# Mixing end with mean squares on token columns, decays behind evictions, and memory beside the ring for layer two's first weight pairs

**Profiler page.** The page is one execution under the profiler, slowest core; times in us unless marked ns, Lnnn a source line. Parts: engine busy times, 40 slices in busy tenths (PEclk is TensorE's granted clock), DMA queues, the critical chain, the costliest instruction groups (busy, mean ns, idle before and its releaser), DMA issues.

```text
span 1603.3 us, 24401 instructions
## 1 busy us (share of the span) xinstructions
PE 1551.2 (97%) x10092; PEld 1437.7 (90%) x10092; DVE 902.9 (56%) x1317; ACT 626.7 (39%) x904; POOL 490.6 (31%) x387
## 2 busy tenths in 40 slices
PE   6999999999999999999899999999999999999997
PEld 6999998778659999999899999978776799999996
DVE  4765433568754765543676553245886457564445
ACT  4433333332454533234653333333424454333363
POOL 2554301412102554400345541013321035453011
PEclk9999999999989999999999999999999799999998
DMA  8555455642145455455435544655311446555530
GB/s 234 138 155 140 125 155 128 177 112 63 53 104 137 135 146 144 126 176 172 106 98 142 156 133 142 163 150 139 90 53 34 131 106 172 144 158 146 151 124 34
DMA packets 375794, 208.03 MB, mean 130 GB/s; under 512 B 50426, under 2 KB 372900, under 8 KB 375556
## 3 DMA queue, kind: packets, MB, share of 16 engines
q1 hardware_dynamic: 373732, 199.13, 45.7%
q0 software_dynamic: 1664, 5.54, 1.1%
q10 hardware_dynamic: 288, 1.81, 0.3%
HBM read 199.60 MB, written 6.85 MB: 129 GB/s over the span
## 4 chain that ended last, share of the span: by engine, by line
PE 89%; ACT 5%; DVE 4%; issue 1%; DMA 0%; POOL 0%; SPq 0%; POOLq 0%; DVEq 0%; ACTq 0%
PE ps L1720 19%; PE ps L1721 19%; PE ps L1722 18%; PE ps L1711 4%; PE ps L1838 4%; PE ps L2010 2%; PE ps L1923 2%; PE ps L1686 1%; PE ps L1834 1%; PE ps L1835 1%; PE ps L1836 1%; PE ps L2218 1%; PE ps L2220 1%; PE ps L2222 1%; PE ps L2190 1%
## 5 line engine op out<-in xcount | busy, mean ns | idle before, releaser
L1168 DVE TENSOR_TENSOR slot_lo<-slot,slot_hi 128x2048 fp32r<-128x2048 f32 (+1 forms) x160 | 324.4, 2031 | 204.4 <-ACT slot_hi L859 204.3
L859 ACT ACTIVATE slot_hi<-slot 128x2048 fp32r<-128x2048 f32 (+1 forms) x160 | 272.7, 1705 | 398.6 <-DMA slot<-in_w_f_up 277.5
L1720 PE MATMUL ps<-u_hi,slot_hi 128*128 128x320 f32 x1344 | 419.3, 312 | 0.5 <-DVE slot_lo L1168 0.4
L1721 PE MATMUL ps<-u_lo,slot_hi 128*128 128x320 f32 x1344 | 414.2, 308 | 0.0
L1722 PE MATMUL ps<-u_hi,slot_lo 128*128 128x320 f32 x1344 | 413.4, 308 | 0.0
L725 POOL TENSOR_TENSOR hidden_tmp<-gate_out,up_out 128x320 f32<-128x320 f32 x88 | 225.2, 2559 | 266.7 <-ACT gate_out L924 266.4
L1720 PEld LDWEIGHTS ps<-u_hi,slot_hi 128*128 128x128 f32 x1344 | 252.1, 188 | 1.2 <-issue 1.2
L1722 PEld LDWEIGHTS ps<-u_hi,slot_lo 128*128 128x128 f32 x1344 | 252.4, 188 | 0.0
L1721 PEld LDWEIGHTS ps<-u_lo,slot_hi 128*128 128x128 f32 x1344 | 251.9, 187 | 0.0
L1721 PE MATMUL ps<-hidden_lo,slot_hi 128*128 128x320 f32 x704 | 217.8, 309 | 0.0
L1722 PE MATMUL ps<-hidden_hi,slot_lo 128*128 128x320 f32 x704 | 217.8, 309 | 0.0
(11 more groups left out here) (312 smaller groups left out, 2338.3 us busy)
## 6 DMA issues: line engine op xcount, KB each, us to landing
slot<-in_w_f_gate SPq DMA_DIRECT2D x88, 512.0 KB, 4.0
slot<-in_w_f_up SPq DMA_DIRECT2D x88, 512.0 KB, 5.3
slot<-in_w_f_down SPq DMA_DIRECT2D x64, 704.0 KB, 4.6
slot<-in_w_in SPq DMA_DIRECT2D x16, 1024.0 KB, 5.4
slot<-in_w_in SPq DMA_DIRECT2D x32, 256.0 KB, 4.4
slot<-in_w_ple_gate SPq DMA_DIRECT2D x8, 1024.0 KB, 5.2
state<-in_state_hgrn SPq DMA_DIRECT2D x8, 512.0 KB, 5.9
slot<-in_w_out SPq DMA_DIRECT2D x16, 256.0 KB, 4.1
```

What stands on the lines that cost most here:

```text
L859: act.activation(hi_of(name), slots[SLOT_OF[name]][:, 0:size_of(name)], ACT.Copy).then_inc(*named(hi_ready, *name))
L1168: dve.tensor_tensor(lo_of(name), slots[SLOT_OF[name]][:, 0:size_of(name)], hi_of(name).bitcast(F32), ALU.subtract).then_inc(*named(lo_read ...
L1720: pe.matmul(bank, hi(k), rhs_hi[k], start=(k == 0), stop=False)
L1721: pe.matmul(bank, hi(k), rhs_lo[k], start=False, stop=False)
```

**Timings so far.**

| what | us |
|---|---|
| median of 3 runs | 1609.2 (1609.12 to 1611.67) |
| the profiled execution's own time | 1605.35 |
| its span | 1603.3 |
| TensorE busy (matmul) | 1551.2 (97%) |
| VectorE busy | 902.9 (56%) |
| ScalarE busy | 626.7 (39%) |
| GpSimd busy | 490.6 (31%) |
| eight state decays of one head on ScalarE | 2.44 |

**Reference program.**

```python
def rmsnorm(x, g):
    xf = x.astype(jnp.float32)
    y = xf * lax.rsqrt(jnp.mean(xf * xf, axis=-1, keepdims=True) + EPS)
    return (y * g.astype(jnp.float32)).astype(x.dtype)
...
    S_new = jnp.exp(b_last[:, :, 0, :])[..., None] * S + jnp.einsum(
        'bhsd,bhse->bhde', kc * jnp.exp(b_last - b), vc)
...
    o_hg = rmsnorm(o_hg, hg_norm) * jax.nn.silu(hgate.reshape(B, T, HG_HEADS, HG_VDIM).astype(jnp.float32))
    mix = jnp.concatenate([att, o_hg.reshape(B, T, HG_WIDTH).astype(att.dtype)], axis=-1) @ w_out
    h = h + rmsnorm(mix, n_mix_post)
    h = h + 0.5 * rmsnorm(swiglu(rmsnorm(h, n_f2_pre), w_f2_gate, w_f2_up, w_f2_down), n_f2_post)
    gate = jax.nn.sigmoid(rmsnorm(h, n_ple_pre) @ w_ple_gate)
    h = h + rmsnorm((p_emb.astype(h.dtype) @ w_ple_proj) * gate, n_ple_post)
```

**Change tried.** In the mixing, a head's state decays become a function of their own, called behind the evictions of the turned probabilities (heads 1 and 2) and behind the roots (head 3). The mean squares go to PSUM with tokens on the partitions, one column for each head; ScalarE takes the root of 4 columns in each of three token tiles, VectorE the reciprocal, and products with the identity spread them. The load of the root's table is called for ahead of this. At a layer's end, layer two's first two weight pairs go to two new slots beside the ring, each with its high and low part in memory where the hidden activations stood; they are split ahead of the gates, not between them. Twelve filler products go in front of the layer's last mean square.

```diff
@@ -45,14 +45,18 @@
 
...
     loads = []
...
         ring(2, ffn(1))
+        if L:
+            for n in range(2):
+                loads[n - len(ffn(1))] = ((L, "gateup1", n), 5 + n)
         ring(0, [(L, kind, i) for kind in ("iq", "kvi") for i in range(2)])
-        loads.extend(((L, kind, i), i + (5 if kind == "hq" else 0))
+        loads.extend(((L, kind, i), i + (7 if kind == "hq" else 0))
                      for kind in ("hf", "hq", "q", "hi", "hgate") for i in range(2))
@@ -350,7 +354,8 @@
 
-        inv_o = place("inv_o", [P, T], at=cursor[0])
+        root_o = place("root_o", [P, 3, HG], at=cursor[0])
+        r_o = place("r_o", [P, 3, HG], at=cursor[0] + 64)
         sq = place("sq", [P, 4 * T + P - TS])
@@ -378,12 +383,16 @@
         slots += [place(f"slot{i}", [P, WORDS], at=blocks_at + 4 * WORDS * b) for i, b in ((2, 1), (3, 2), (4, 3))]
-        slot_hi = [place(f"slot{i}_hi", [P, WORDS], F32R, at=blocks_at + 4 * WORDS * b)
-                   for i, b in enumerate((4, 5, 0, 3))]
-        slots += [place(f"slot{5 + i}", [P, WORDS], at=blocks_at + 4 * WORDS * (4 + i)) for i in range(2)]
+        beside = shared + 4 * KT * T
+        slots += [place(f"slot{5 + i}", [P, WORDS], at=beside + 4 * WORDS * i) for i in range(2)]
+        slot_hi = {i: place(f"slot{i}_hi", [P, WORDS], F32R, at=blocks_at + 4 * WORDS * b)
+                   for i, b in enumerate((4, 5, 0, 3))}
+        for i in range(2):
+            slot_hi[5 + i] = place(f"slot{5 + i}_hi", [P, WORDS], F32R, at=beside + 4 * WORDS * (2 + i))
+        slots += [place(f"slot{7 + i}", [P, WORDS], at=blocks_at + 4 * WORDS * (4 + i)) for i in range(2)]
         slot_lo = [place(f"slot{i}_lo", [P, WORDS], F32R, at=at) for i, at in enumerate(
             (slots_at, slots_at + 4 * WORDS, blocks_at + 4 * WORDS, blocks_at + 8 * WORDS, blocks_at + 12 * WORDS,
-             blocks_at + 16 * WORDS, blocks_at + 20 * WORDS))]
+             beside, beside + 4 * WORDS, blocks_at + 16 * WORDS, blocks_at + 20 * WORDS))]
         ple_raw, ple_lo = (place(f"ple_{a}", [P, WORDS], dt, at=ffn_small) for a, dt in (("raw", F32), ("lo", F32R)))
@@ -503,7 +512,7 @@
         v_own_ready = sig("v_own_ready")
-        o_ready, inv_o_ready, r_o_ready = sig("o_ready"), sig("inv_o_ready"), sig("r_o_ready")
+        root_o_ready, r_o_ready = sig("root_o_ready"), sig("r_o_ready")
         state_decayed, states_done = sig("state_decayed"), sig("states_done")
@@ -573,7 +582,9 @@
                 earlier = load_before(name)
-                if earlier is not None:
+                if SLOT_OF[name] in (5, 6):
+                    wait_of(sp, tile_done, name[0] - 1, "down2", 2 * KT - 1)
+                elif earlier is not None:
                     wait_of(sp, tile_done, *earlier)
@@ -1037,6 +1048,8 @@
                     act.activation(scaled[1][:, h, :], bank, ACT.Square).then_inc(*once(auxa_read))
...
+                def decay_states(h):
                     for b in range(SEQS):
@@ -1046,11 +1059,13 @@
                 keep_head(0)
+                decay_states(0)
                 keep_head(1)
...
                              lambda b: b.rearrange("p (h t) -> p h t", h=4))
+                decay_states(1)
                 for g in range(2):
@@ -1060,15 +1075,21 @@
                 ins.then_inc(*once(exped))
+                warm_root()
                 split_hi((L, "out", 0))
...
                          lambda b, m=m: b[0:m, :].rearrange("p (n t) -> p n t", n=4))
+                decay_states(2)
                 keep_head(3)
-                act.wait_ge(inv_o_ready.sem, inv_o_ready.at(L, 1))
-                act.activation(inv_o[:, :], inv_o[:, :], ACT.Sqrt).then_inc(*once(r_o_ready))
+                act.wait_ge(auxd_done.sem, auxd_done.at(L, AUXD["ms_o"] + 1))
+                for t, (_, m) in enumerate(TOK_TILES):
+                    ins = act.activation(root_o[0:m, t, :], ps[0:m, (2, 7)[AUXD["ms_o"] % 2], HG * t:HG * t + HG],
+                                         ACT.Sqrt, bias=eps[0:m, 0:1])
+                ins.then_inc(*once(root_o_ready))
+                decay_states(3)
                 wait_of(act, mix_read, L, "hgate", 1, 1)
@@ -1097,6 +1118,8 @@
                                  6: [lambda: split_hi((L, "ple", 3))]})
+                split_hi(ahead((L, "ple", 3), 1))
+                split_hi(ahead((L, "ple", 3), 2))
                 root_of(L, "x", 3)
@@ -1106,8 +1129,6 @@
                         ple_square(L, j - 1)
-                    if j in (4, 6):
-                        split_hi(ahead((L, "ple", 3), j // 2 - 1))
                 ple_square(L, KT - 1)
@@ -1581,11 +1602,12 @@
                 feature_tile("hgate", 1, 1, hgate)
-                bank = auxd(L, "ms_o")
-                dve.tensor_scalar(inv_o[:, :], bank[:, 0:T], EPS, float(P) ** -2, ALU.add, ALU.mult
-                                  ).then_inc(*once(auxd_read))
-                own(auxd_read, L, AUXD["ms_o"] + 1)
-                dve.reciprocal(inv_o[:, :], inv_o[:, :]).then_inc(*once(inv_o_ready))
+                own(auxd_read, L, AUXD["ms_o"])
+                dve.wait_ge(root_o_ready.sem, root_o_ready.at(L, 1))
+                dve.sem_inc(*once(auxd_read))
+                for t, (_, m) in enumerate(TOK_TILES):
+                    ins = dve.reciprocal(r_o[0:m, t, :], root_o[0:m, t, :])
+                ins.then_inc(*once(r_o_ready))
                 add_states(3)
@@ -1630,7 +1652,9 @@
                 split_lo((L, "ple", 3))
+                split_lo(ahead((L, "ple", 3), 1))
                 column_of(L, "x", 3)
+                split_lo(ahead((L, "ple", 3), 2))
                 wait_of(dve, r_pre_ready, L, 3)
@@ -1644,10 +1668,7 @@
                         ple_y_of(j - 1)
-                    if j == 5:
-                        split_lo(ahead((L, "ple", 3), 1))
                 ple_y_of(KT - 1)
-                split_lo(ahead((L, "ple", 3), 2))
                 norm_out(L, 3, 7, (L + 1, 0, 0) if L + 1 < LAYERS else None)
@@ -2166,15 +2187,19 @@
                     wait(auxa_read, auxa_read.at(L, AUXA[f"o{h}"] + 1))
-                    ins = pe.matmul(bank[32 * h:32 * h + 32, 0:T], mean_head[:, 0:32], scaled[1][:, h, :],
-                                    start=True, stop=True)
+                    for t, (a, m) in enumerate(TOK_TILES):
+                        ins = pe.matmul(bank[0:m, HG * t + h:HG * t + h + 1], scaled[1][:, h, a:a + m],
+                                        mean_head[:, 0:1], start=(h == 0 and t == 0), stop=(h == HG - 1 and t == 2),
+                                        skip_group_check=True)
                 ins.then_inc(*once(auxd_done))
...
                     bank = auxd(L, f"r_o{h}")
-                    pe.matmul(bank[:, 0:T], mean_head[32 * h:32 * h + 1, :], inv_o[32 * h:32 * h + 1, :],
-                              start=True, stop=True).then_inc(*once(auxd_done))
+                    for t, (a, m) in enumerate(TOK_TILES):
+                        ins = pe.matmul(bank[:, a:a + m], r_o[0:m, t, h:h + 1].to_broadcast([m, P]),
+                                        identity[0:m, 0:m], start=True, stop=True, skip_group_check=True)
+                    ins.then_inc(*once(auxd_done))
 
@@ -2308,6 +2333,8 @@
                             same(tile_done, L, "ple", j // 2)
+                wait_of(pe, gate_scaled, L, "ple", 2)
+                keep_going(2, 12)
                 mean(L, "y", 3, 0)
```

More of the change, by code:

```diff
@@ L471, in build @@
         tokens_in = sig("tokens_in")
-        slot_in = [sig(f"slot{i}_in") for i in range(7)]
+        slot_in = [sig(f"slot{i}_in") for i in range(9)]
         ple_in = sig("ple_in")
```

**Predicted.** It took TensorE, busy for 97% of the span, to bound the kernel, with time won only where it idles or runs at half clock. 9.6 + 1.4 + 4.3 + 3 + 3, about 21 us off 1609.2, gave 1588 us (1577 to 1601).

**Effect.** The edit saved 0.67% of the run time.

| | before | after |
|---|---|---|
| median, us | 1610.43 (4 runs, 1609.12 to 1612.17) | 1599.28 (4 runs, 1598.58 to 1602.07) |
| ratio to before, 95% interval | | 0.9933 (0.9916 to 0.9951) |
| the profiled execution's own time, us | 1605.35 | 1598.58 |
| its span, us | 1603.3 | 1596.8 |
| TensorE busy, us | 1551.2 (97%) | 1563.0 (98%) |

The kernel is faster by 11.2 us in the medians; 21 were forecast. The two profiled executions differ by 6.5 us in their spans, since the one of before was among the quick ones of its kind.

A forecast was written before the change was run, and what follows sets the result against it.

The forecast's parts named there:

- Early gap: Each layer's late mixing: TensorE's 2.15 us wait for an eviction behind eight decays closes, 4.8 us a layer, 9.6 in all.
- The smaller sample wait: In the mixing, a smaller wait for sample evictions gives 0.7 us a layer.
- End of layer one: Splits leave the last gates: 4.3 us between middle and last mean square; fillers keep the clock up: 2 us, spread included.
- End of the kernel: At the kernel's end, filler products keep the clock up through the means and the spread behind them: 1 us.
- End of the mixing: Row of 320 reciprocals and one table load leave the path to the wait before the roots' spread: 3 us in all.
- The wait it expected before the spread: End of the mixing: the spread needs a bank freed behind the last decays, so a gap of 1.5 to 2 us stays.
- the clock might fall: End of the mixing: the clock probably falls again; if not, 12.2 us at 0.50 halve, 6 us in that layer.
- its way to end slower: Longer wait for last decays stretches half clock 5 us a layer, early gap merely moves: 1613 us; chance of slower 0.05.

**Why the prediction was right about the way and wrong about the size.**

The kernel became faster by 11.2 us (ratio 0.9933, 0.9916 to 0.9951). This is the sum of two gains and one loss, and they make up the result within their intervals. The layers' ends alone, put on the kernel before, gave 7.7 us. The state decays behind the evictions gave 10.4 us in the traces, and some 14 us (good to about 8) as the difference of two timed kernels. The new end of the mixing alone, put on the kernel before, cost 9.2 us; with only that end put back to rows, the changed kernel took 1587.85 us in place of 1599.28. The main cause of the shortfall is that at this new end TensorE's clock falls to 0.50 and the work behind it runs at that clock: with its one-column mean squares widened to 128 columns and the last head's decays moved ahead of the roots, the clock stayed at 1.00, and the kernel took 1580.13 us.

- **Early gap, forecast 9.6 us for both layers: right.** The trace shows 5.0 and 4.4 us. The products of the turned probabilities waited 2.15 us for an eviction behind eight decays; they now wait under 0.4 us, and the clock over these 15 us is 1.00 in place of 0.77. The smaller sample wait, forecast at 0.7 us a layer, gave 0.5. That the gap's term agrees so closely is in part luck of the traced executions: with only the layers' ends changed, the same wait of 2.15 us left the clock at 0.77 over these 15 us in layer one and at 1.00 in layer two.
- **End of layer one, forecast 4.3 us and 2 us: right.** The last mean square comes 4.1 us earlier after the middle one, because no split of 1.8 us on ScalarE and 2.3 us on VectorE stands between the last gates. The filler keeps the clock up (1.00 over the last mean squares, where it was 0.50), and the way from there to the next block's mean square is 2.7 us shorter.
- **End of the kernel, forecast 1 us: half of it.** It gave 0.5 us; the last mean squares start no earlier behind the middle ones than before (16.99 us against 16.73), and only the work behind them gains.
- **End of the mixing, "I count 3 us in all": wrong, and this is the step that failed.** It cost 10.8 us in the traces, from the fourth head's last sample products to the output's mean square: 9.1 us in layer one and 1.7 in layer two, where the kernel before itself ran at half clock for some 20 us. The prediction let the reciprocals over 320 columns and the table load leave the path, and priced the last decays behind the roots, but put no price on what came in on TensorE. The wait it expected before the spread, 1.5 to 2 us, was 0.55 us in layer two and none in layer one, since the products ahead of the spread filled the time, partly or wholly at half clock; with the mean squares widened it was 1.89 us. It foresaw that the clock might fall, and its way to end slower had the half clock longer by 5 us a layer, in sum about the size of the loss; but it put that down to a longer wait, not to the new products. Three things were left out, and a fourth was foreseen:
  - The mean squares went from 8 records of 320 columns, 1.5 us, to 24 records of one column, which take 3.0 to 4.4 us. Each still loads 128 columns of weights, and these loads fill 4.33 of the 4.38 us in layer one.
  - The clock falls in or right behind these one-column products, though TensorE is busy without a gap in the profile. With the decays moved ahead of the roots, TensorE waited for nothing from the mean squares to the spread, and the clock still went to 0.50. With the same products made 128 columns wide it stayed at 1.00 through them.
  - The spread went from 8 records to 24. At half clock it takes 7.1 us against 4.0; with the clock held it took 4.1.
  - The last head's decays (2.44 us) now start after the roots, and the bank that the spread needs is freed by VectorE's addition behind them. This is the wait that the prediction named; it shows in full only once the products ahead of it run at full clock.

Either the one-column products or the wait behind the decays brings the clock down for the spread and the output products behind it. Taking away the wait alone gave 1597.95 us and the one-column products alone 1598.34 us, nothing against 1599.28; taking away both gave 1580.13 us, with the clock at 1.00 from the mean squares through the output products. From the sample value product to the output's mean square, where all these kernels do the same work, the kernel with both edits takes 34.9 us in layer one where the changed kernel takes 40.9 and 39.6. That pair, more than the time of either piece, is where the missing gain went. Ten records of 8 columns stand ahead of the mean squares in each of these kernels; whether they have a part in the fall, no run separates. Why the clock stays down for 10 us in one layer and for 20 in another stays open too. The Trainium skill, "TensorE: Matmul & The Clock Gate", section "What's actually happening", names two states of the clock, 1.2 and 2.4 GHz. The traces agree: in half microseconds of the changed kernel it reads 1.00 up to 461.5 us, 0.72 in the next one and 0.50 from 462.0 on, so the 0.68 over 461.0 to 463.0 us is a mean over a change of state.

The table load that left the path was worth nothing. The Trainium skill, "ScalarE: Activation LUTs", section "What ACT_TABLE_LOAD costs", gives about 1283 ns for such a load. The trace agrees with 1.28 us. But with the table loaded earlier and the rows kept, the spread began 4.18 us behind the end of the last square, just as in the kernel before, and after the same wait of 1.50 us: VectorE's reciprocal of 2.15 us stands ahead of the root and also ahead of the state addition that frees the bank. In the kernel before, the load ended only 0.1 us after this reciprocal.

**What to carry to other kernels.**

When a reduction on TensorE is turned so that its result has one column, price it by its weight loads and count the records that replace the old ones, not by the elements it leaves to the other engines. A stretch in which TensorE is busy with thin products can cost the clock as a wait does; look at the granted clock beside the busy share. Where two causes can each bring the clock down, removing one may measure next to nothing, as here; take away both before either is ruled out.

**What the runs showed of the hardware that was not expected.**

The granted clock fell with TensorE busy for the whole of the stretch: 0.68 over 461.0 to 463.0 us and 0.50 after it in the changed kernel, inside 24 one-column records. Twelve such records at the end of layer one (1.24 us, right behind the filler products) left it at 1.00. How long it stays down differs between equal stretches of one execution: in the kernel before it was back some 10 us after the spread began in layer one and some 20 us after in layer two. This is probably most of the scatter between runs: the kernel before spread over 1602 to 1615 us in each group of 19 runs, with a mean granted clock of 0.982 in the fastest and 0.975 in the slowest of the second group, and the kernel whose clock holds in the mixing over 1580.06 to 1580.53 us in 4.
